# LayerNorm statistics gathered tile by tile between the matmuls of the product ahead

## What was changed

The three norms use new functions. The mean of the first four tiles, doubled by the scale 2.0 and so the mean over four tiles, serves as a shift: it is taken off tiles 4 to 7 while they are summed and off tiles 0 to 3 afterwards, all within the product. Squares of the shifted tiles go to TensorE in the order 4, 0, 5, 1, 2, 6, 3, 7. `statistics` puts the mean matmuls of tile m-1, and the variance matmuls that are due, after the sixth of eight weight tiles of chunk m. What is left of the mean (`level`) is taken off by GpSimd, and its square is taken off the mean of squares. The small projection's input is transposed ahead of the down product, its banks change, and the loops of the down product are written out. In the first norm GpSimd also makes the low part of one weight chunk.

```diff
+            def level_tiles(n):
+                pool.wait_ge(squared, KD * (n + 1))
+                pool.wait_ge(level_ready, n + 1)
+                for k in range(KD):
+                    pool.tensor_tensor(x_exact[:, k, :], x_exact[:, k, :], level[:, :], ALU.subtract).then_inc(levelled, 1)
+                    if n == 0 and k == 1:
+                        pool.wait_ge(hi_ready, BASE["gu"] + 2)
+                        pool.tensor_tensor(w_lo[1][:, 0:KD * P], raw[1][:, 0:KD * P], w_hi[1][:, 0:KD * P].bitcast(F32),
+                                           ALU.subtract).then_inc(lo_ready, 1)
...
                     for k in range(KD):
+                        if between is not None and k == 6:
+                            between(4 * i + j)
...
+            def tile_mean(n, k):
+                b, first = (bank[4], 0) if k < HALF else (bank[6], HALF)
+                pe.wait_ge(drained, DRAINED[name] + per * (k + 1))
+                pe.matmul(b[:, :], mean_r[:, :], x_hi[:, k % HALF, :], start=k == first, stop=False)
+                mm = pe.matmul(b[:, :], mean_r[:, :], x_lo[:, k % HALF, :], start=False, stop=k == first + HALF - 1)
...
+            def tile_variance(n, at):
+                pe.wait_ge(squared, KD * n + at + 1)
+                pe.matmul(bank[5][:, :], mean_f[:, :], tile_sq[n][at % 3][:, :], start=at == 0, stop=at == KD - 1
+                          ).then_inc(var_done, 1)
+            def statistics(n, m):
+                if m:
+                    tile_mean(n, m - 1)
+                for at in range(*SQUARED_IN.get(m - 1, (0, 0))):
+                    tile_variance(n, at)
...
-            tiles("o0", q_hi, q_lo)
-            for k in range(KD):
-                mean(0, k)
-            variance(0)
+            tiles("o0", q_hi, q_lo, between=lambda m: statistics(0, m))
+            statistics(0, KD)
...
+            def level_norm(n):                                  # ScalarE
+                act.wait_ge(mean_done, n + 1)
+                act.activation(level_sq[:, :], bank[6][:, :], ACT.Square).then_inc(level_squared, 1)
+                act.copy(level[:, :], bank[6][:, :]).then_inc(level_ready, 1)
+                act.wait_ge(var_ready, n + 1)
+                act.activation(rstd[:, :], rstd[:, :], ACT.Sqrt, bias=eps[:, 0:1]).then_inc(std_ready, 1)
+                if n == 1:
+                    project_out(0)
+                    split_hi(q_proj, 3, SIZE["proj0"])
+                    project_out(1)
+                for k in range(KD):
+                    affine_tile(n, k)
+                    if n == 1 and k == 0:
+                        split_hi(q_proj + 1, 0, SIZE["gate0"])
+                    if n == 1 and k == 2:
+                        second_early("gate0")
...
+            def add_residual(n, k, psum, chunks):               # VectorE
+                if k < HALF:
+                    sum_exact(k, psum)
+                else:
+                    dve.wait_ge(preshifted, HALF * n + k - HALF + 1)
+                    dve.tensor_tensor(x_exact[:, k, :], x_exact[:, k, :], psum, ALU.add).then_inc(summed, 1)
+                minus(x_lo[:, k % HALF, :], x_exact[:, k, :], x_hi[:, k % HALF, :].bitcast(F32)
+                      ).then_inc(drained, 2 if n == 1 else 1)
+                if HALF <= k < KD - 1:
+                    preshift(n, k + 1)
+                for s in {4: (0,), 5: (1, 2), 6: (3,)}.get(k, ()):
+                    minus(x_exact[:, s, :], x_exact[:, s, :], shift[n][:, :]).then_inc(shifted, 1)
...
+            def level_norm(n):                                  # VectorE
+                dve.wait_ge(level_squared, n + 1)
+                dve.wait_ge(var_done, KD * (n + 1))
+                minus(rstd[:, :], bank[5][:, :], level_sq[:, :]).then_inc(var_ready, 1)
+                dve.wait_ge(std_ready, n + 1)
+                dve.reciprocal(rstd[:, :], rstd[:, :]).then_inc(rstd_ready, 1)
+                for k in range(KD + 2):
+                    if k < KD:
+                        dve.wait_ge(levelled, KD * n + k + 1)
+                        dve.tensor_tensor(x_exact[:, k, :], x_exact[:, k, :], rstd[:, :], ALU.mult).then_inc(normed, 1)
+                    if k >= 2 and n != 2:
+                        dve.wait_ge(affine, done + k - 1)
+                        minus(x_lo[:, k - 2, :], x_exact[:, k - 2, :], x_hi[:, k - 2, :].bitcast(F32)).then_inc(x_ready, 1)
```

More of the change, by code:

```diff
@@ L63 @@
 assert all(b % RAW == 0 for b in BASE.values())
-PROJ_BANKS = [(0, 2, 6, 4), (0, 2, 0, 2)]
+PROJ_BANKS = [((2, 3), (0, 1), (4, 7), (5, 6)), ((0, 1), (2, 3), (0, 1), (2, 3))]
+SQUARES = (4, 0, 5, 1, 2, 6, 3, 7)
+SQUARED_IN = {4: (0, 2), 5: (2, 5), 6: (5, 7), 7: (7, 8)}
+HALF = KD // 2
 SLOT_TILES = (NE + 1) * TT
@@ L119, in ahead_of, with quads @@
     return [j + 1]
-def quads(eng, name, step, peel=False):
+def quads(eng, name, step, peel=False, unroll=False):
     first, rounds = BASE[name] // RAW, COUNT[name] // RAW
@@ L133, in straight @@
                 step(first + i, i, j, i == rounds - 1 and j == RAW - 1)
-    if end - start > 2:
+    if end - start > 2 and not unroll:
         straight(0, start)
@@ L237, in build @@
         sig = at("sig", [P, KD, SEQ], F32, G + 16 * KB)
-        pt_hi = [at(f"pt_hi{l}", [P, KP, SEQ], R32, G + (88, 28)[l] * KB) for l in range(2)]
-        pt_lo = [at(f"pt_lo{l}", [P, KP, SEQ], R32, G + (92, 32)[l] * KB) for l in range(2)]
+        pt_hi = [x_hi[:, KD - KP:, :], at("pt_hi1", [P, KP, SEQ], R32, G + 28 * KB)]
+        pt_lo = [x_lo[:, KD - KP:, :], at("pt_lo1", [P, KP, SEQ], R32, G + 32 * KB)]
         sq = [at(f"sq{i}", [P, SEQ], F32, G + (58 + 2 * i) * KB) for i in range(2)]
         rstd = at("rstd", [P, SEQ], F32, G + 62 * KB)
+        tile_sq = [[at(f"tile_sq{n}_{i}", [P, SEQ], F32, G + (80, 88, 80)[n] * KB + 2 * i * KB) for i in range(3)]
+                   for n in range(3)]
+        shift = [at(f"shift{n}", [P, SEQ], F32, G + (86, 94, 86)[n] * KB) for n in range(3)]
+        level = at("level", [P, SEQ], F32, G + 58 * KB)
+        level_sq = at("level_sq", [P, SEQ], F32, G + 60 * KB)
         he = at("he", [P, TT, KE * P], F32, G + 16 * KB)
@@ L313, in build @@
         y_hi_ready = sem("y_hi_ready")
+        shift_done = sem("shift_done")
+        shift_copied = sem("shift_copied")
+        preshifted = sem("preshifted")
+        shifted = sem("shifted")
+        level_squared = sem("level_squared")
+        level_ready = sem("level_ready")
+        var_ready = sem("var_ready")
+        levelled = sem("levelled")
         mean_done = sem("mean_done")
@@ L555, in _ @@
                       allow_small_or_imprecise_dtypes=True).then_inc(built, 1)
+            def level_tiles(n):
[7 more added lines that the diff above has]
+                                           ALU.subtract).then_inc(lo_ready, 1)
+            level_tiles(0)
+            level_tiles(1)
             pool.wait_ge(mix_lo, 2 * KD)
@@ L563, in _ @@
             pool.dma_start(by_slot, list_rows[:, :]).then_inc(list_cleared, 16)
+            level_tiles(2)
             pool.wait_ge(list_cleared, 16)
@@ L645, in free_of, with tiles @@
                     pe.wait_ge(drained, value)
-            def tiles(name, m_hi, m_lo, ahead=0, slots=SPLIT, arriving=None):
+            def tiles(name, m_hi, m_lo, ahead=0, slots=SPLIT, arriving=None, between=None):
                 def step(q, i, j, last):
@@ L657, in step @@
                         if name == "gate0":
-                            pe.wait_ge(proj_out, 1)
+                            pe.wait_ge(proj_out, 2)
                         for k in range(KD + LAG):
@@ L672, in step @@
                     weights(q, j)
-                    if name == "gate0" and i == 0 and j == 2:
-                        pe.wait_ge(proj_out, 2)
                     if not isinstance(i, int) or i or ahead:
@@ L700, in values @@
                 quads(pe, name, step)
+            def tile_mean(n, k):
+                name, per = (("o0", 1), ("down", 2), ("o1", 1))[n]
+                b, first = (bank[4], 0) if k < HALF else (bank[6], HALF)
+                pe.wait_ge(drained, DRAINED[name] + per * (k + 1))
+                pe.matmul(b[:, :], mean_r[:, :], x_hi[:, k % HALF, :], start=k == first, stop=False)
+                mm = pe.matmul(b[:, :], mean_r[:, :], x_lo[:, k % HALF, :], start=False, stop=k == first + HALF - 1)
+                if k == HALF - 1:
+                    mm.then_inc(shift_done, 1)
+                if k == KD - 1:
+                    mm.then_inc(mean_done, 1)
+            def tile_variance(n, at):
[7 more added lines that the diff above has]
+                    tile_variance(n, at)
             def mean(n, k):
-                name, per = (("o0", 1), ("down", 2), ("o1", 1), ("turn", 1))[n]
+                name, per = "turn", 1
                 pe.wait_ge(drained, DRAINED[name] + per * (k + 1))
@@ L733, in step @@
                     weights(q, j)
-                    free_of(DRAINED[name] + (0 if layer == 0 else max(0, j - 1)))
```

(137 more changed lines are left out.)

## The computation

```python
def layer_norm(x, g, b):
    mu = jnp.mean(xf, axis=-1, keepdims=True)
    var = jnp.mean(jnp.square(xf - mu), axis=-1, keepdims=True)
    y = (xf - mu) * lax.rsqrt(var + LN_EPS) * g + b
...
        x = layer_norm(DEEPNORM_ALPHA * x + mix, ln_g[i, 0], ln_b[i, 0])   # mix: heads @ w_o
        ff = swiglu(x, ...)          # layer 0; layer 1: moe_swiglu
        x = layer_norm(DEEPNORM_ALPHA * x + ff, ln_g[i, 1], ln_b[i, 1])
        x = x + (p[i] @ ple_w_proj[i]) * jax.nn.sigmoid(x @ ple_w_gate[i])
```

## Where the time went without the edit

| | us |
|---|---|
| time, median of 3 runs (1535.61 to 1537.69) | 1536.18 |
| the profiled execution, its own time | 1532.25 |
| its span in the profile | 1530.5 |
| PE busy (6,496 instructions) | 1354.5 (88%) |
| DVE busy | 647.5 (42%) |
| ACT busy | 580.8 (38%) |
| POOL busy | 169.1 (11%) |
| DVE reciprocal `rstd`, line 1550, share of the chain of waits | 1% |
| PE matmuls of lines 633 to 635, share of the chain of waits | 67% |

### Its profile

One profiled execution on the slowest core, in us unless ns is written; L12 is line 12 of the kernel. 1 busy time (PEld: TensorE's weight loads), 2 busy tenths in 40 slices (PEclk: granted clock), 3 DMA queues, 4 the chain that ended last, 5 costly groups with the idle time before them and its releaser, 6 DMA issues.

```text
span 1530.5 us, 17642 instructions
## 1 busy us (share of the span) xinstructions
PE 1354.5 (88%) x6496; PEld 1118.3 (73%) x6497; DVE 647.5 (42%) x899; ACT 580.8 (38%) x810; POOL 169.1 (11%) x129
## 2 busy tenths in 40 slices
PE   7999789899999999989999977975997999886478
PEld 6889777588888788857778966734886988775246
DVE  4333645533333323264432365454433433554553
ACT  3223633532323222163323232242645544564351
POOL 0000000000000000000000000012444323454100
PEclk9999889999999999999999988986999999998589
DMA  7323002123233432123375400106767765787301
GB/s 188 103 85 95 1 28 83 55 84 108 86 105 89 120 94 82 54 69 109 73 65 107 88 1 15 55 21 206 244 195 241 235 197 161 248 291 242 110 15 55
DMA packets 202984, 172.36 MB, mean 113 GB/s; under 512 B 7384, under 2 KB 186672, under 8 KB 202928
## 3 DMA queue, kind: packets, MB, share of 16 engines
q1 hardware_dynamic: 197616, 153.19, 35.7%
q0 software_dynamic: 4784, 16.30, 3.0%
q10 hardware_dynamic: 528, 2.10, 0.5%
HBM read 161.58 MB, written 9.98 MB: 112 GB/s over the span
## 4 chain that ended last, share of the span: by engine, by line
PE 74%; DVE 8%; issue 6%; DMA 5%; ACT 4%; POOL 2%; POOLq 0%; SPq 0%; ACTq 0%; DVEq 0%; PEldq 0%
PE bank L633 23%; PE bank L634 22%; PE bank L635 22%; PE bank L715 2%; DMA raw<-moe_w_down 1%; DMA raw<-moe_w_gu 1%; DMA y_dram<-y_tok,store_i 1%; POOL w_lo L597 1%; DVE rstd L1550 1%; DVE w_lo L1466 1%; PE bank L786 1%; DMA x_tok<-x 1%; PE bank L790 1%; PE bank L931 1%; ACT w_hi L1390 1%
## 5 line engine op out<-in xcount | busy, mean ns | idle before, releaser
L1466 DVE TENSOR_TENSOR w_lo<-raw,w_hi 128x1024 fp32r<-128x1024 f32 (+4 forms) x212 | 295.8, 1400 | 268.1 <-ACT w_hi L1117 172.3
L633 PE MATMUL bank<-x_hi,w_hi 128*128 128x512 f32 x736 | 291.4, 396 | 23.0 <-DVE x_lo L1466 18.7
L634 PE MATMUL bank<-x_lo,w_hi 128*128 128x512 f32 x736 | 289.4, 393 | 0.0
L635 PE MATMUL bank<-x_hi,w_lo 128*128 128x512 f32 x736 | 289.2, 393 | 0.0
L1117 ACT CAST w_hi<-raw 128x1024 fp32r<-128x1024 f32 (+2 forms) x141 | 149.7, 1063 | 178.8 <-PE bank L635 158.9
L633 PE MATMUL bank<-w_hi,x_hi 128*128 128x256 f32 (+2 forms) x608 | 188.5, 310 | 17.7 <-issue 8.0
L634 PE MATMUL bank<-w_lo,x_hi 128*128 128x256 f32 (+2 forms) x608 | 186.4, 307 | 0.0
L635 PE MATMUL bank<-w_hi,x_lo 128*128 128x256 f32 (+2 forms) x608 | 186.2, 306 | 0.0
L633 PEld LDWEIGHTS bank<-x_hi,w_hi 128*128 128x128 f32 x736 | 139.9, 190 | 60.1 <-issue 17.9
L635 PEld LDWEIGHTS bank<-x_hi,w_lo 128*128 128x128 f32 x736 | 139.8, 190 | 29.9
L634 PEld LDWEIGHTS bank<-x_lo,w_hi 128*128 128x128 f32 x736 | 140.1, 190 | 28.4
(11 more groups left out here) (251 smaller groups left out, 1840.3 us busy)
## 6 DMA issues: line engine op xcount, KB each, us to landing
raw<-moe_w_gu SPq DMA_DIRECT2D x32, 768.0 KB, 4.4
raw<-ffn_w_gu SPq DMA_DIRECT2D x44, 512.0 KB, 3.8
raw<-moe_w_gu SPq DMA_DIRECT2D x32, 640.0 KB, 5.6
raw<-a_w_qkv SPq DMA_DIRECT2D x24, 512.0 KB, 3.7
raw<-moe_w_down SPq DMA_DIRECT2D x16, 768.0 KB, 7.8
raw<-ffn_w_down SPq DMA_DIRECT2D x16, 704.0 KB, 4.5
raw<-ple_w_gate SPq DMA_DIRECT2D x16, 512.0 KB, 4.0
raw<-kvf_w SPq DMA_DIRECT2D x16, 512.0 KB, 7.7
```

Source lines behind the costliest of these rows:

```text
L633: pe.matmul(o, s_hi, m_hi, start=start, stop=False, skip_group_check=True)
L634: pe.matmul(o, s_hi, m_lo, start=False, stop=False, skip_group_check=True)
L635: return pe.matmul(o, s_lo, m_hi, start=False, stop=stop, skip_group_check=True)
L1466: return dve.tensor_tensor(dst, a, b, ALU.subtract)
```

## On the chip

Slower: a run takes 0.88% more time than it did.

The changed kernel took 1548.66 us in the median of 6 runs (1545.03 to 1555.2), the kernel before 1536.93 beside it: ratio 1.0088, 95% interval 1.0066 to 1.0110. It is slower by 12 to 13.5 us: the medians lie 11.7 us apart, and the ratio stands for 13.5. Measured again on another occasion it was 1.0095 (1.0070 to 1.0120).

A forecast was written before the change was run, and what follows sets the result against it. TensorE was taken as full in the products: first norm 9.2 + 12.0 = 21.2 against 20.4 us, second gains near 1, third 0.7. Sum -1 us, about +3 with GpSimd hindering VectorE; +2 taken: 1538 us, range 1531 to 1545.

The forecast's parts named there:

- three outcomes: Whole kernel: faster by over 0.2% chance 0.24, within 0.2% 0.37, slower by over 0.2% 0.39.
- What lengthens the product: Product ahead of each norm: seven mean and seven variance tiles moved in add about 9.2 us, no idle time hides them.
- The serial rest of the join: First norm, last product matmul to next product: serial chain 3.8 us, then subtraction to affine 8.2, so 12.0 us.
- GpSimd beside VectorE: Norms, GpSimd subtracting while VectorE scales: if they hinder each other, likelier than not, first and third lose 1 to 3 us each.
- +2 for the sum: All three norms: -1 us without GpSimd and VectorE hindering each other, about +3 with it; +2 taken.
- The third norm: Third norm: the change gains about 0.7 us.
- The way to a faster kernel: Product and join: added matmuls fill waits, shorter idle keeps TensorE's clock up, saving some 2 us a norm, so 1530 us.

## Looking back

### Why the prediction was wrong

1538 us was forecast, range 1531 to 1545, with slower as the likeliest of three outcomes that lay close together; 1548.66 was measured, against 1536.93 for the kernel before. The direction was the likelier one; the size was missed, and the time lies above the range. The main cause: GpSimd's 24 subtractions and VectorE's operations beside them slow each other, and that is 10.3 of the 13.2 us that the stages with the three norms lost. The prediction had named this and sized it too small.

**What lengthens the product: right.** The forecast was that each product becomes 9.2 us longer by seven mean and seven variance tiles, since the product had no idle time. Measured from its first matmul to its last, the first product went from 44.08 to 53.38 us, the third from 44.05 to 53.39, with TensorE busy throughout. The down product of the second norm went from 124.84 to 131.5 only, but its length is uncertain by 3.9 us without any change to it: the kernel before, with work added to GpSimd alone, made it in 120.96.

**The serial rest of the join: right where nothing collides.** 12.0 us were forecast from the last product matmul to the next product in the first norm. With GpSimd's subtractions left out it is 12.00, and the whole stage is 0.95 us longer than before (0.8 forecast); with them it is 14.82. In the second norm the forecast was 28.5 us for the lengthening of the product and the way to the gate product together, without a working. With the subtractions left out the way took 19.18, and with the forecast's own 9.2 that makes 28.4; with them it took 22.17.

**GpSimd beside VectorE: the step that failed.** The prediction gave this "1 to 3 us each" in the first and third norm, nothing in the second, and then took +2 for the sum. It is the main cause of the outcome: without the 24 subtractions the three stages took 322.3 us, with them 332.6, before the change 319.4. That is 10.3 of 13.2 us lost, 6.85 of them in the first norm, 2.5 in the second, 0.95 in the third. So the term was too small by far in the first norm, the second was left out, and in the third even the lower bound of 1 was not quite reached. The prediction gave no working for its 1 to 3. What it would have had to count is every operation: in the first norm all that GpSimd overlapped but the first scaling took 1.75 instead of 0.68 us. The first three scalings took 4.12 us instead of 1.90 and four more operations 1.75 instead of 0.68, so VectorE was 6.5 us late at the end of them.

TensorE's loss of 6.85 us came about in three parts. The join, from the end of the product to the next product, took 2.8 us longer. The next product takes its tiles one by one and was slowed as well: from its first matmul to the first SiLU it took 17.58 us against 13.55. In these 4.0 us TensorE waited 2.3 us more, and the same 49 matmuls took 15.28 us instead of 13.53, at a granted clock of 0.71 against 0.86; the longer waits come ahead of the lower clock. The windows of the join and of that stretch (us, then busy time of PE, PEld, DVE, ACT and POOL, then the granted clock as a share of 2.4 GHz, DMA share, GB/s), in the changed kernel:

```profile
267.98:282.80 14.82, 1.76 (x5) 0.70 (x5) 11.35 (x9) 8.44 (x12) 10.50 (x7) 0.77 0.24 70
282.80:300.38 17.58, 15.28 (x49) 11.22 (x50) 11.73 (x13) 9.60 (x13) 4.36 (x3) 0.71 0.00 0
```

The same with the subtractions left out:

```profile
268.78:280.78 12.00, 1.76 (x5) 0.70 (x5) 8.15 (x9) 6.27 (x10) 2.34 (x1) 0.87 0.29 85
280.78:294.33 13.55, 13.53 (x49) 9.74 (x50) 8.93 (x13) 11.35 (x15) 0.00 (x0) 0.86 0.01 2
```

That the collision depends on both operands lying in SBUF is shown, not argued. With the reciprocal written to PSUM, scalings took 0.67 us each beside GpSimd in the first norm (0.61 in the third), while the low parts between them, with both operands in SBUF, still took 1.18. And subtractions of GpSimd on spare tiles, added to the kernel before, slowed that by 0.36% (0.13 to 0.59), though its statistics were where they always were. By the Trainium skill, "SBUF — State Buffer", section "Who interferes with whom", a VectorE instruction with two SBUF inputs contends with a GpSimd instruction that reads SBUF, and one with at most one SBUF input does not, outside certain fast modes. The traces agree on both halves: 1.75 against 0.61 us. By the summary of that page of the Trainium skill ("Summary: rules for kernel authors") the one that comes second waits until the other's instruction has finished. One operation of each in turn would make 0.61 and 1.23, that is 1.84 us; measured were 1.67 to 1.69 from one start to the next on either engine, which comes near but does not show it.

**The third norm, the second step that failed: a gain of 0.7 was forecast, 3.9 us were lost.** Only 0.95 of it is the collision: with the subtractions left out it still took 74.34 us against 71.39. The prediction gave no working for its 0.7; what it had wrong is how much the join and the product behind it shrink. The product grew by 9.3, the join shrank by 7.2 (18.97 to 11.74), and the router's product took 9.21 us instead of 8.37; for the forecast, join and router together had to shrink by 10, and they shrank by 6.4. In the windows the clock moves the other way than the prediction's case for a faster kernel had it. Before: the join, then the router's product:

```profile
990.14:1009.11 18.97, 11.60 (x33) 5.35 (x31) 11.20 (x14) 8.42 (x13) 0.00 (x0) 0.98 0.00 0
1009.11:1017.48 8.37, 8.33 (x16) 1.51 (x16) 3.32 (x7) 4.88 (x7) 0.00 (x0) 0.84 0.00 0
```

The changed kernel with the subtractions left out, the same two:

```profile
998.83:1010.57 11.74, 3.02 (x6) 1.09 (x5) 7.02 (x7) 3.81 (x7) 0.00 (x0) 0.75 0.00 0
1010.57:1019.78 9.21, 9.17 (x16) 1.59 (x16) 3.31 (x7) 4.88 (x7) 0.00 (x0) 0.76 0.00 0
```

The statistics had kept TensorE at work for 11.6 us of the join. Moved out of it, they leave 3.0, and the granted clock of the join falls from 0.98 to 0.75, that is from nearly all of it at 2.4 GHz to half of it at 1.2; that of the router's product from 0.84 to 0.76. The last variance tile ran slow too: its two passes took 1.9 us there and 1.02 in the first norm, where the matmuls just ahead of them took 0.50 and 0.39 us and not 0.72 and 0.63 as here:

```profile
1001.15 0.72 PE L743 MATMUL bank<-x_hi,mean_r 128*128 128x512 f32 x1 [2.15 <-DVE x_lo L1555]
1001.66 0.63 PE L744 MATMUL bank<-x_lo,mean_r 128*128 128x512 f32 x1
1002.09 1.91 PE L752 MATMUL bank<-tile_sq,mean_f 128*128 128x512 f32 x2
```

By the Trainium skill, "TensorE: Matmul & The Clock Gate", section "HAM oscillation — how this bites in real kernels", gaps in TensorE's work bring its clock down; the trace agrees, with the numbers above. How much of the 3.6 us by which the forecast was missed without the collision is the clock's is not settled: the router's product took 0.8 more and the variance tile 0.9 more at the lower clock, by these rows, and no run held the clock up. In the first norm the same removal, from 11.5 to 1.8 us of TensorE work in the join, cost the next product next to nothing: 13.40 us of busy time at a granted 0.87 before, 13.53 at 0.86 with the subtractions left out.

**The way to a faster kernel, that the added matmuls fill waits in the product and a shorter idle stretch keeps the clock up: did not happen.** There were no waits to fill; the product grew by the full length of what was put in. And the wait ahead of the next product became longer, not shorter, in the first norm from 7.43 to 10.91 us, with the granted clock of the stretch behind it falling from 0.87 to 0.71.

**What stays open.** Without the subtractions the three stages are 2.9 us above the kernel before, or about 7 if the down product's shorter time is taken for it; the collision remains the largest part either way, but its share is less certain than its size. Between the first sigmoid and the o1 product all changed kernels are 0.7 to 0.9 us longer, (252.8 against 253.5 to 253.8), on code that differs only in the banks from which the small projection is read; no run tells why.

### What to carry to other kernels

Work moved from behind a product into it gains only if the product has holes: here TensorE was busy throughout, so 9.3 us went in, and 8.4 us came out of the first join and 7.2 of the third even with nothing colliding. An idle engine is no free helper for one that is on the path: before giving GpSimd a share, look which operations of VectorE run at that moment and how many of their operands lie in SBUF, and count every one of them as longer by nearly one of GpSimd's (here 1.07 us beside operations of 1.24), or put one operand into PSUM. And an experiment that leaves arithmetic out of a kernel with routing is to be read by stages ahead of the router, not by its total.

### What the runs showed of the hardware that was not expected

- Beside a 128x512 subtraction of GpSimd (1.24 us), a VectorE operation on 128x512 f32 took mostly 1.18 to 1.76 us with both operands in SBUF, 0.61 to 0.69 with one in PSUM, and the reciprocal 3.35 as ever.
- A longer idle stretch of TensorE can also be paid for in clock: the same 49 matmuls behind the first norm took 13.53 us at a granted 0.86 after a wait of 8.09 us, and 15.28 at 0.71 with waits of 10.91, 1.65 and 0.64; the same 16 passes of the router took 8.33 us at a granted 0.84 and 9.17 at 0.76.
- The down product, by the same TensorE program, took 124.84 us in one trace and 120.96 in another. Some 1.7 us of the difference are eight matmuls at the start that came 0.42 us apart (granted clock 0.91 in the first 20 us against 1.00), the rest is a pace of 0.233 us a matmul against 0.229 at a granted 1.00 in both; the cause of that is open.
